# First modulation blocks in six places, w_in in column groups, and two norms' shift and scale applied as columns

### What is the reference?

```python
def reference(x, c, ...):                  # x (1, 512, 1024), c (1, 1024), DEPTH = 2
    cond = jax.nn.silu(c)
    for i in range(DEPTH):
        mod = cond @ ada_w[i] + ada_b[i]   # (1024,) @ (1024, 6144)
        sh_m, sc_m, g_m, sh_f, sc_f, g_f = jnp.split(mod[:, None, :], 6, axis=-1)
        hm = rms_norm(x, norm_mix_gain[i]) * (1.0 + sc_m) + sh_m
        y = nsa_mixer(hm, ...) if i % 2 == 0 else mlstm_mixer(hm, ...)
        x = x + g_m * y
        hf = rms_norm(x, norm_ffn_gain[i]) * (1.0 + sc_f) + sh_f
        x = x + g_f * moe_ffn(hf, ...)     # 32 experts, top 2
# nsa_mixer: h @ w_in (1024 x 1840) -> q, k, v of three branches, gates; kc and vc are
# compressed by a two-layer network (w1: 2048 x 256 twice), then attention and w_out
```

### What does the change do?

The first six blocks of the first layer get a place each (`a` to `f`), and later blocks follow the letters of `ADA_AT`, each waiting only for the last block in its place. The mixer's shift and scale are summed over partitions into columns (the accumulated block as stationary operand, a column of ones as moving one), so that they are per-partition scalars of the transposed activations. They are applied while the transposed tiles are taken out of PSUM, by four operations on each of two engines in place of one. The gains and biases for them come as rows and are transposed once. GpSimd's shift falls away for these two norms. Projections begin as soon as tile 0 is transposed; the other tiles' transposes stand between its column groups. `w_in` is loaded in four column groups and no longer in eight slices of rows. `w1` is loaded after 14 of the 16 projection groups. In the first layer's expert loop the next layer's sums move from the loop's steps to a place before the last step.

```diff
+ROWS_FROM = 5
+ROWS_0 = ADA_BLOCKS - ROWS_FROM
+ADA_AT = "abcdefabefababab"
+COLS_0, COLS_1 = 64, 448
...
+        w_in0 = [area[:, KD * 512 * g:min(KD * 512 * (g + 1), A_KTZ)].rearrange("p (k n) -> p k n", k=KD) for g in range(4)]
...
+            def ada_load_0(b):
+
+                which = ADA_AT[b]
+                before = ADA_AT.rfind(which, 0, b)
+                if before >= 0:
+                    sp.wait_ge(sem("ada_acc"), before + 1)
+                sp.dma_start(ada_at[which], ada_rows[0, :, :, b * ADA_W:(b + 1) * ADA_W]).then_inc(sem(f"ada_loaded_{which}"), 16)
...
-            sp.wait_ge(sem("filled"), BIAS_ZEROED)
-            ada_pairs(0, 2)
-            sp.dma_start(cs[:, :], consts).then_inc(sem("consts"), 16)
-            w_in_load(0, 1)
-            ada_pairs(2, 2)
-            sp.dma_start(xs[:, :, :], x_d).then_inc(sem("x_ready_0"), 16)
-            ada_pairs(4, ADA_FIRST - 4)
-            sp.dma_start(gain_tile[0], norm_mix_gain[0:1, :].to_broadcast([P, D])).then_inc(sem("norm_gain"), 16)
-            w_in_load(1, KD - 1)
+            def w_in_load(g):
+                sp.dma_start(w_in0[g], w_rows[:, :, 512 * g:min(512 * g + 512, NSA_COLS)]).then_inc(sem(f"w_in_{g}"), 16)
+
+            for b in range(3):
+                ada_load_0(b)
+            sp.dma_start(cs[:, :], consts).then_inc(sem("small_inputs"), 16)
...
+            sp.wait_ge(sem("filled"), MODS_ZEROED)
+            sp.dma_start(mods[0:1, G_M:ADA_COLS], ada_b[0:1, G_M:ADA_COLS]).then_inc(sem("small_inputs"), 16)
+            ada_load_0(3)
+            sp.dma_start(xs[:, :, :], x_d).then_inc(sem("x_loaded"), 16)
+            ada_load_0(4)
+            ada_load_0(5)
+            w_in_load(0)
+            ada_load_0(6)
+            w_in_load(1)
+            ada_load_0(7)
+            w_in_load(2)
+            ada_load_0(8)
+            w_in_load(3)
+            ada_load_0(9)
...
-            ada_pairs(ADA_FIRST, ADA_BLOCKS - ADA_FIRST)
-
-            sp.wait_ge(sem("proj0_ready"), 4 * NT)
+            for b in range(10, ADA_BLOCKS):
+                ada_load_0(b)
+
+
+            sp.wait_ge(sem("proj0_ready"), 4 * NT - 2)
...
-            norm_shift(0)
...
-            norm_shift(2)
...
+            def column_sums(acc, b, at, n=3):
+
+                for c in range(n):
+                    ins = pe.matmul(ps[:, 6 if at == COLS_0 else 7, at + 3 * b + c:at + 3 * b + c + 1], acc[:, c * P:(c + 1) * P],
+                                    ones[:, 0:1], start=True, stop=True, skip_group_check=True)
+                return ins
...
+            for b in range(2, ROWS_FROM):
+                ada_columns(b)
+            tile_transposes(0, 0, 0)
+            ada_columns(ROWS_FROM)
+            pe.wait_ge(sem("hT_a"), 1)
+            pe.wait_ge(sem("hT_d"), 1)
             for g in range(4):
-                nsa_project(2, g)
-                if ADA_FIRST + 8 + g < ADA_BLOCKS:
-                    ada_sum(g % 2, ADA_FIRST + 8 + g)
+                nsa_project(0, g)
+                if g == 0:
+                    ada_sum(ROWS_FROM)
+
+                    pe.wait_ge(sem("norm_std"), NT)
+                if g < 3:
+                    if g:
+                        for half in "ad":
+                            pe.wait_ge(sem(f"hT_{half}"), g + 1)
+                    tile_transposes(0, g + 1, 4)
+            ada_sum(ADA_FIRST)
+            for t in range(1, 3):
+                pe.wait_ge(sem("hT_a"), t + 1)
+                pe.wait_ge(sem("hT_d"), t + 1)
+                for g in range(4):
+                    nsa_project(t, g)
+                    ada_sum(ADA_FIRST + 4 * t - 3 + g)
+            ada_sum(ADA_BLOCKS - 1)
...
             kcv_transposes(0)
             nsa_transposes(0)
-            for g in range(4):
-                nsa_project(3, g)
+            nsa_project(3, 0)
             kcv_transposes(1)
             nsa_transposes(1)
+            for g in range(1, 4):
+                nsa_project(3, g)
             kcv_transposes(2)
+            kcv_transposes(3)
             nsa_transposes(2)
-            kcv_transposes(3)
...
+            def norm_take(n, t, bank=None):
+
+                if n % 2 == 0:
+                    act.wait_ge(sem("mods_folded"), n // 2 + 1)
...
+                for k in range(4):
+                    ins = act.activation(hTk[:, k, t * P:(t + 1) * P], ps[:, bank, k * P:(k + 1) * P], ACT.Identity,
+                                         bias=shift_c[:, k:k + 1], scale=scale_c[:, k:k + 1])
+                ins.then_inc(sem("hT_a"), 1)
...
+            def norm_scale(n, t):
+                dve.wait_ge(sem("norm_std"), NT * n + t + 1)
+                link(dve.reciprocal(rstd[:, t:t + 1], rstd[:, t:t + 1]))
...
+                    dve.tensor_scalar(hnt[:, t, :], xs[:, t, :], rstd[:, t:t + 1], None, ALU.mult).then_inc(sem("hn_ready"), 1)
...
+            for b in range(ROWS_FROM):
+                ada_block(b)
+
+            norm_scale(0, 0)
+            ada_block(ROWS_FROM)
+            fold(0)
+            norm_take(0, 0)
+            for t in range(1, NT):
+                norm_scale(0, t)
+            for t in range(1, NT):
+                ada_block(ADA_FIRST + t - 1)
+                norm_take(0, t, 5)
+            for b in range(ADA_FIRST + 3, ADA_BLOCKS):
+                ada_block(b)
```

More of the change, by code:

```diff
@@ L60 @@
 assert ADA_BLOCKS * ADA_W == ADA_COLS
+ROWS_FROM = 5
+ROWS_0 = ADA_BLOCKS - ROWS_FROM
+ADA_AT = "abcdefabefababab"
+COLS_0, COLS_1 = 64, 448
+SMALL_INPUTS = 5 * 16
 SH_M, SC_M, G_M, SH_F, SC_F, G_F = (D * i for i in range(6))
-assert ADA_FIRST * ADA_W >= SC_M + D and ADA_FIRST % 2 == 0
+assert ADA_FIRST * ADA_W >= SC_M + D and ROWS_FROM * ADA_W + P == G_M
 GRANT = 1
@@ L102 @@
 assert A_KC >= SLOT and A_CBLK <= AREA
+A_ADA = A_KTZ + 2 * KD * ADA_W
+assert A_ADA <= A_V and NSA_COLS - 3 * 512 == 304
 DH2 = D // 2
@@ L205, in build_trunk @@
         hTk = hT[:, :].rearrange("p (k s) -> p k s", k=KD)
-        gain_tile = [hT[:, 0:D], arena[:, KD * ADA_W:KD * ADA_W + D]] + 2 * [ada_buf[:, :, :].rearrange("p k n -> p (k n)")[:, 0:D]]
+        gain_tile = [arena[:, KD * ADA_W:KD * ADA_W + D], ada_buf[:, :, :].rearrange("p k n -> p (k n)")[:, 0:D]]
+        cols = mods[:, ROWS_FROM * ADA_W:ROWS_FROM * ADA_W + 64]
+        shift_c, scale_c, bias_c = cols[:, 0:8], cols[:, 8:16], cols[:, 32:48]
+        gain_rows = hT[0:32, 0:P]
+        ada_at = {"a": ada_buf[:, :, :], "b": arena[:, 0:KD * ADA_W], "c": hn[:, 0:KD * ADA_W], "d": hT[:, D:D + KD * ADA_W],
+                  "e": area[:, A_KTZ:A_KTZ + KD * ADA_W], "f": area[:, A_KTZ + KD * ADA_W:A_ADA]}
+        for which in "bcdef":
+            ada_at[which] = ada_at[which].rearrange("p (k n) -> p k n", k=KD)
         ssq, rstd, eps = small[:, 0:4], small[:, 4:8], small[:, 104:105]
-        w_in0 = area[:, 0:A_KTZ].rearrange("p (k n) -> p k n", k=KD)
+        w_in0 = [area[:, KD * 512 * g:min(KD * 512 * (g + 1), A_KTZ)].rearrange("p (k n) -> p k n", k=KD) for g in range(4)]
         w1 = area[:, 0:2 * CMP_CHUNKS * CMP_HIDDEN].rearrange("p (a m n) -> p a m n", a=2, m=CMP_CHUNKS)
@@ L308, in _, with ada_load_1 @@
         def _(sp):
[L309 to L321, removed]
+            def ada_load_0(b):
[4 more added lines that the diff above has]
+                sp.dma_start(ada_at[which], ada_rows[0, :, :, b * ADA_W:(b + 1) * ADA_W]).then_inc(sem(f"ada_loaded_{which}"), 16)
+            def ada_load_1(i, read):
+                which = "b" if i < NEXT_FIRST and i % 2 else "a"
+                sp.wait_ge(sem("ada_acc"), read)
+                cols_i = slice(i * ADA_W, (i + 1) * ADA_W)
+                sp.dma_start(ada_at[which], ada_rows[1, :, :, cols_i]).then_inc(sem(f"ada_loaded_{which}"), 16)
+                sp.dma_start(ada_bias[0:1, "ab".index(which), :], ada_b[1:2, cols_i]).then_inc(sem(f"ada_loaded_{which}"), 16)
             def expert_load(l, e_expr, u, before=None, y_before=None):
@@ L429, in _ @@
                     sp.wait_ge(sem("scores"), NT * HEADS)
[L430 to L437, removed]
+                    sp.dma_start(gain_tile[0], norm_ffn_gain[0:1, :].to_broadcast([P, D])).then_inc(sem("gain"), 16)
+                ada_load_1(i, ADA_BLOCKS + max(i - 1, 0))
+            sp.wait_ge(sem("ada_acc"), ADA_BLOCKS + NEXT_FIRST)
             moe_loads(0)
@@ L488, in norm_shift @@
             def norm_shift(n):
-                shift = SH_F if n % 2 else SH_M
                 for t in range(NT):
-                    pool.wait_ge(sem("hn_scaled"), NT * n + t + 1)
-                    pool.tensor_tensor(hnt[:, t, :], hnt[:, t, :], mods[:, shift:shift + D], ALU.add)\
+                    pool.wait_ge(sem("hn_scaled"), NT * (n // 2) + t + 1)
+                    pool.tensor_tensor(hnt[:, t, :], hnt[:, t, :], mods[:, SH_F:SH_F + D], ALU.add)\
                         .then_inc(sem("hn_ready"), 1)
@@ L546, in moe_pool @@
                 pool.sem_inc(sem("z_whole"), 1)
-            norm_shift(0)
+            pool.wait_ge(sem("ada_acc"), 10)
```

(206 more changed lines are left out.)

123 lines of the change are left out of this document (64 added, 59 removed).

### Where does the old version spend its time?

How to read it: one execution, slowest core, us unless ns; L and a number is a source line. 1 busy time by engine, 2 the same in 40 slices (tenths; PEclk the granted TensorE clock), 3 DMA queues, 4 the chain that set the end, 5 groups by cost and what they waited for, 6 DMA issues and landing times.

```text
span 1949.4 us, 18927 instructions
## 1 busy us (share of the span) xinstructions
PE 1558.0 (80%) x6639; PEld 701.0 (36%) x6639; DVE 618.8 (32%) x1201; ACT 347.5 (18%) x864; POOL 229.6 (12%) x305
## 2 busy tenths in 40 slices
PE   1797799998788778788783999989598778888874
PEld 0354556654322222222221454454432222222221
DVE  5676579876210100000015334052400100000002
ACT  0213258731000100000002011140110100000000
POOL 1100000002111111111112000100111111111100
PEclk9999759999899999999995989989599999999997
DMA  9652300055699999999998432040479999999996
GB/s 329 225 188 75 130 1 2 2 173 200 276 421 420 420 419 416 417 414 413 406 391 315 168 126 90 26 162 33 176 303 421 420 420 420 419 413 414 419 404 248
DMA packets 127445, 542.68 MB, mean 278 GB/s; under 512 B 23627, under 2 KB 60780, under 8 KB 75941
## 3 DMA queue, kind: packets, MB, share of 16 engines
q1 hardware_dynamic: 116516, 525.23, 67.5%
q0 software_dynamic: 10880, 16.82, 2.4%
HBM read 536.99 MB, written 23.86 MB: 288 GB/s over the span
## 4 chain that ended last, share of the span: by engine, by line
PE 48%; DMA 38%; DVE 7%; SPq 3%; issue 2%; ACT 2%; POOL 1%; POOLq 0%; DVEq 0%; ACTq 0%
DMA area<-in_moe_w_up 34%; PE ps L793 8%; PE ps L816 7%; PE ps L890 6%; PE ps L752 5%; PE ps L625 5%; PE ps L873 3%; PE ps L710 3%; PE ps L723 2%; PE ps L739 2%; DVE ada_acc L1339 1%; SPq L334 1%; DMA ada_bias<-in_ada_b 1%; PE ps L613 1%; DVE hn L1384 1%
## 5 line engine op out<-in xcount | busy, mean ns | idle before, releaser
L793 PE MATMUL ps<-area,hT 128*64 128x512 f32 x2144 | 540.5, 652 | 189.5 <-DMA area<-in_moe_w_up 186.4
L793 PEld LDWEIGHTS ps<-area,hT 128*64 128x64 f32 x2144 | 155.7, 148 | 528.6 <-issue 283.1
L1682 DVE TENSOR_TENSOR hT<-hT,ps 128x256 f32<-128x256 f32 x67 | 28.2, 421 | 787.1 <-ACT hT L1180 787.1
L816 PE MATMUL ps<-area,hT 128*64 128x512 f32 x1072 | 244.6, 598 | 2.9 <-ACT hT L1184 2.9
L1180 ACT ACTIVATE hT<-ps 128x256 f32<-128x256 f32 x67 | 25.7, 383 | 694.9 <-PE ps L793 694.9
L816 PEld LDWEIGHTS ps<-area,hT 128*64 128x64 f32 x1072 | 77.2, 138 | 156.0 <-issue 154.7
L890 PE MATMUL ps<-area,hT 128*128 128x512 f32 x256 | 114.1, 603 | 0.0
L752 PE MATMUL ps<-area,hT 128*128 128x512 f32 x256 | 110.4, 593 | 1.2 <-ACT hT L1269 0.8
L625 PE MATMUL ps<-area,hT 128*128 128x512 f32 (+1 forms) x256 | 102.6, 557 | 3.2 <-ACT hn L1071 2.2
L515 POOL COPY row_cur<-slot_row 128x1 int32 (+1 forms) x67 | 13.0, 194 | 760.1 <-DVE hn L1691 760.1
L1691 DVE TENSOR_TENSOR hn<-ps,arena 128x512 f32<-128x512 f32 x67 | 46.3, 691 | 159.6 <-PE ps L816 159.6
(11 more groups left out here) (271 smaller groups left out, 1575.7 us busy)
## 6 DMA issues: line engine op xcount, KB each, us to landing
area<-in_moe_w_gate SPq DMA_DIRECT2D x134, 1024.0 KB, 14.5
area<-in_moe_w_up SPq DMA_DIRECT2D x134, 1024.0 KB, 18.1
area<-in_moe_w_down SPq DMA_DIRECT2D x134, 1024.0 KB, 13.6
ada_buf<-in_ada_w SPq DMA_DIRECT2D x21, 1536.0 KB
arena<-in_ada_w SPq DMA_DIRECT2D x11, 1536.0 KB
area<-in_mlstm_w_in SPq DMA_DIRECT2D x3, 4096.0 KB, 15.0
area<-in_nsa_w_in SPq DMA_DIRECT2D x8, 920.0 KB, 14.2
area<-in_nsa_cmp_w SPq DMA_DIRECT2D x2, 2048.0 KB, 12.3
```

The lines of the kernel that those rows point to most:

```text
L793: ins = pe.matmul(ps[64 * h:64 * h + 64, 0, :].rearrange("p (m n) -> p m n", m=2), xbT[u][:, k % 4, k // 4, :], w_gu(u)[:, :, k, h * 256:( ...
L816: ins = pe.matmul(ps[64 * half:64 * half + 64, 4, :], hidT[:, k % 2, k // 2, :], w_dn(u)[:, k, half * 512:(half + 1) * 512], start=(k == 0 ...
```

### How fast was the old version?

| | |
|---|---|
| median of three runs | 1947.79 us (1947.65 to 1954.4) |
| the profiled execution | 1951.52 us, span 1949.4 us |
| TensorE busy, share of span | 1558.0 us, 80% |
| VectorE busy | 618.8 us, 32% |
| ScalarE, GpSimd busy | 347.5 us, 229.6 us |
| DMA | 542.68 MB, mean 278 GB/s |
| mean granted clock of TensorE | 0.912 |
| granted clock, 160 to 200, 200 to 250, 250 to 300 us | 0.90, 0.70, 0.66 |
| TensorE busy in 0 to 50, 50 to 75 us | 8.65 us, 11.80 us |

### Did it help?

New time over old: 0.9903, so faster.

The changed kernel takes 1932.11 us (median of 8 runs, 1924.88 to 1937.16) where the kernel before, in the same sessions, takes 1949.05 us (8 runs): ratio 0.9903, 95% interval 0.9882 to 0.9925. It is 17 us faster, about half of the 33 us forecast, and its time lies 2 us above the top of the forecast range (1930 us).

The account below looks back on a forecast made before the run. The prediction took the first six modulation blocks (VectorE's operations and waits for transfers) as the first bound where the change acts. It summed 1947.8 - 28 - 5 = 1915 us, likeliest 1916, range 1902 to 1930 us.

Parts of the forecast that it names:

- The first projection at about 46 us: First layer's front: six block places and tile 0's norm alone let projections start at about 46 us, 26 us earlier.
- only the first transfer is waited for: First six modulation blocks: with own places, VectorE no longer waits 7.7, 6.8 and 9.9 us between pairs.
- Tiles 1 to 3 pay 2 us of transposes each inside the projections: First layer's projections: transposes of tiles 1 to 3 add 2 us each, 6 us in all.
- Tile 3's projections would end near 164 us: End of the first layer's projections: tile 3, 25 us without transposes, ends near 164 us and not at 183.
- The compression weights' load of 15 us hidden behind tile 3's last two groups: Before compression: load starts near 154, lands near 169, nearly hidden; compression starts near 171 and not at 198.7.
- The mixer norm of the second layer, 5 to 6 us saved without GpSimd's shift: Before the mLSTM: shift (2.4 us) leaves the path, VectorE's add falls from 3.24 to about 1.3; some 6 us less.
- The next layer's sums, moved within the first expert loop, bring nothing: First expert loop: the moved sums lie under its weight transfers, so no gain.
- 28 us were expected of the front: First layer up to compression: start near 171 us and not at 198.7, 28 us less.
- 5 of the second norm: Norm before the mLSTM: entered in the sum as 5 us less.
- strongest way to the other side: Transfers starve projections and TensorE's low clock lasts longer, giving the gain back: 1950 us; slower overall had chance 0.03.
- The first half: Of the strongest way to the other side: transfers of weights and blocks starve the first layer's projections; no separate size.
- The second half: Of the strongest way to the other side: TensorE's granted clock, 0.66 to 0.70 between 200 and 300 us, stays low longer.

Follow-up runs that it names:

- The first trace: Profiled execution of the changed kernel, unaltered: 1926.85 us, span 1925.0 us, against a span of 1949.4 us for the kernel before.
- The second trace: The changed kernel, unaltered, traced again with the follow-up experiments: span 1930.3 us; its runs there had a median of 1932.09 us.

### Why was the prediction wrong?

The main cause of the measured outcome: the change wins 26.2 us at the first projection (45.98 against 72.22 us) and loses half of it between tile 2 and tile 3, because it moves the last modulation sums from beside tile 2's projections to behind them. ScalarE works in the order of its program, and there the square root of tile 0's head norm stands behind the copies of these sums. VectorE waits 10.6 us for that root, and tile 3 starts 16.7 us after tile 2 has ended (130.9 to 147.5), where before it was 3.5 us (154.7 to 158.2). With the root alone moved ahead of the last three copies, tile 3 starts 9.0 us sooner and the kernel takes 1921.3 us against 1932.1. With the last sum alone moved behind tile 2's projections in the kernel before, tile 3 starts 10.8 us later and the time goes from 1950.6 to 1967.4 us.

- **The first projection at about 46 us: right, at 45.98.** The prediction reckoned with a place for each of the first six blocks and with tile 0 alone ahead of the first projection. These reasons were right too, though not that only the first transfer is waited for: the fifth block landed at 32.2 us, 3 us after VectorE was done with the fourth. With two places in place of six the first projection starts at 52.8 us. So the places bring 6.8 us of the 26, and the rest of the new front, which starts with tile 0 alone, some 19; its parts were not taken singly.
- **Tiles 1 to 3 pay 2 us of transposes each inside the projections: right in kind, too large.** In the chain a tile's transposes take 0.87 us there, 2.6 us in all and not 6. Tile 2 ends at 130.9 us, where it ended at 154.7.
- **Tile 3's projections would end near 164 us: wrong, at 176.1, and this is the step that failed.** The sum took the transposes as the only thing added between the tiles and so left the old gap of 3.5 us as it was. It looked at what TensorE had to run, and not at where ScalarE's program put the root. ScalarE's order there is the same in both kernels: the root stands behind all copies. What the change moved is the last sum in TensorE's program, from after the tenth projection group to after the twelfth, and with it the last copy and the root; that chain, 14.4 us long in the trace before, had 11 us of projections beside it, and now has none. The gap also slowed the group behind it: tile 3's first group took 9.45 us, where a group in full flow takes 6.87. With the root moved ahead the kernel still takes 1921.3 us and not the forecast 1916.
- **The compression weights' load of 15 us hidden behind tile 3's last two groups: right.** It was issued at 165.2 us and nothing waited for it. With the load put back behind all 16 groups compression starts at 190.1 us and the kernel takes 7.2 us more (1939.3 us). But compression started at 184.9 and not at 171, because it stood behind the late tile 3.
- **The mixer norm of the second layer, 5 to 6 us saved without GpSimd's shift: right in its mechanism, a little low in size.** The stretch from the first add of the expert outputs to the first mLSTM projection went from 27.9 to 20.7 us, 7.2 us. A pass of GpSimd put back there costs 4.0 us of it, and slows VectorE's adds from 1.28 to 2.79 us. The Trainium skill, in "SBUF — State Buffer", section "Who interferes with whom", says that GpSimd and a VectorE operation with two inputs in SBUF exclude each other on a shared pair of ports; the trace agrees, 2.79 and 3.24 us beside the pass against 1.28 without. The other 3.2 us were not tried alone. The scaling is now an operation with one tensor input (0.75 us) where it had two (1.28, and 2.81 beside GpSimd), and the pass put back was somewhat lighter than the old shift (1.9 to 2.9 us a tile against 2.4 to 3.3).
- **Not foreseen: TensorE's clock behind that norm.** Before, the first 8.5 us of mLSTM projections ran at a mean granted clock of 0.67, with matmuls of up to 1193 ns; after, at 1.00, the longest 668 ns. The 128 matmuls take 57.95 us before and 55.17 after, 2.8 us less. All five traces of the changed kernel and of its variants that leave this norm alone have the short form, both traces with the old norm the long one. It isn't GpSimd's pass, for with it put back the clock was at 1.00 too. In the changed kernel TensorE ran 16 transposes in one piece, 3.7 us, right before the projections; before, it ran the last two sets of 8 apart, idle for 3.1 us ahead of the one and 1.6 us ahead of the other. With the pass put back it was idle for 2.2 and 0.4 us there. That this made the difference was not tried.
- **The next layer's sums, moved within the first expert loop, bring nothing: not settled.** They now are 5.8 us on the chain near the end of the first expert stage. From its first matmul to the first add of the expert outputs the two traces with the old order show 539.0 and 537.3 us, and the six with the sums moved 536.6 to 541.9, four of them 541.0 or more. No gain is seen, and a cost of some 2 us on average lies within the spread of single traces.

In the sum, 28 us were expected of the front and 5 of the second norm. The first trace has 13.8 us at compression and 10.0 at the norm and the projections behind it, which is nearly its whole gain of 24.4 us. The medians have 17 us. The second trace of the same program, at 19 us, shows where such a difference sits: its attention stage took 215.2 us at a granted clock of 0.82, against 209.1 at 0.85.

The prediction's strongest way to the other side was that transfers starve the projections and that the low clock behind them lasts longer. The first half did not come: nothing in tiles 0 to 2 waited for `w_in`. The second half came in part: the attention stage takes 215.1 to 215.3 us in four of the six traces with the change, 4.4 us more than the 210.8 and 210.7 us of the two traces without it. This looks like a second loss, smaller than the gap. It isn't shown to come from the change, for the changed kernel itself also ran the stage in 209.1 us, and its cause stays open.

### What carries over to other kernels?

When a stage is pulled forward, follow each engine's own program through the seam behind it, and ask for each operation that starts a long chain what stands ahead of it in its own queue. A cheap copy of another job's result, made late by a third engine's order, cost half of this change, and one moved line gave back 10.8 us. A chain that was hidden beside work must still have work beside it when that work moves.

### What did the runs show of the hardware?

- The same program ran its attention stage at a mean granted clock of 0.85 in one execution and 0.82 in another, 209.1 and 215.2 us. Differences of 6 us between single traces are thus no evidence of a change here. Eight runs of the changed kernel spread over 12 us.
- A switch of ScalarE's function table shows as 1.28 us in the chain, and the root starts at once behind it (133.61 + 1.28, then 134.90). The Trainium skill, in "ScalarE: Activation LUTs", section "What ACT_TABLE_LOAD costs", has about 1283 ns for the load, which the trace confirms, and a drain of about 1380 ns on top for every switch. That drain is not to be seen here: the copy before ended at 133.59, and the load began at 133.61.
- Tile 3's first group took 9.45 us behind the gap and 6.87 us is what a group takes in full flow. With the gap shortened from 16.7 to 7.5 us it still took 8.83 us: most of the slow restart stayed. The granted clock was 0.75 in that group behind the long gap and 0.81 behind the shorter one. In the kernel before, with a gap of 3.5 us, all of tile 3 ran at 1.00.
